# Two half-size matrix products side by side in three layers, one projection unit moved, two stage barriers removed

### What is the reference?

```python
# layer 1: forgetting attention, 8 heads of 64 (beside an mLSTM)
logits = einsum('bhqd,bhkd->bhqk', qb, k) * scale + fq[..., :, None] - F[..., None, :]
p = softmax(where(causal, logits, -inf)); o = einsum('bhqk,bhkd->bhqd', p, v)
# layer 2: SSD, 8 heads of 64, state 128, two groups (beside a pooling branch)
cb = einsum('bclgn,bcsgn->bgcls', cm, bm)
y  = einsum('bgcls,bgecls,bcsgep->bclgep', cb, exp(segsum(a)), x)     # times silu(z), then rms norm
# layer 3: gated delta rule (8 heads of 128) and sparse attention (8 heads of 128, 2 key heads)
gk = gk * rsqrt(sum(gk * gk) + EPS)                                    # per head
score = einsum("bqh,bqhs->bqs", iw, relu(einsum("bqhd,bsd->bqhs", iq, ik)))   # 8 index heads of 64
keep the top 128 keys of each query;  o = softmax over those keys;  z gates the delta rule's output
```

### What was edited?

In layers 1 and 2 the steps are put in pairs of two heads. Layer 1's logits of the two heads use 64 rows of the array each, and its values and those of layer 2 fill 64 columns each, into the two halves of one bank; the padded buffers and the memsets that cleared them are gone. The steps wait longer for their operands (logits four steps ahead, values seven; in the SSD five), with more buffers. In the SSD the z units end earlier and eight parts of the output projection are put into slots 27 to 34. In layer 3 the index scores are made in pairs by rows, the eight sums for the key norm in pairs by columns (two partial sums, added by VectorE), z2a has five units and z2b three, both barriers are dropped, and only the second step of the sparse attention waits for the masks. The diff is cut to its core.

```diff
-    ("small2", 1), ("iq", 4), ("dq", 8), ("dk", 2), ("dv", 2), ("gateb", 8), ("z2a", 4), ("z2b", 4),
+    ("small2", 1), ("iq", 4), ("dq", 8), ("dk", 2), ("dv", 2), ("gateb", 8), ("z2a", 5), ("z2b", 3),
...
-        def stage_end(eng, mine, name):
-            mine.mark("stage", name)
-            eng.wait_ge(tensor_out, tensor_at.find("stage", name))
-            eng.wait_ge(scalar_out, scalar_at.find("stage", name))
-            eng.wait_ge(vector_out, vector_at.find("stage", name))
-            eng.wait_ge(gpsimd_out, gpsimd_at.find("stage", name))
...
-        fq, fk = arena[:, 36:40, :], arena[:, 40:48, :]
-        fv = arena[:, 48:56, :].rearrange("p (t a) n -> p t (a n)", a=2).rearrange("p t (h d) -> p t h d", h=FOX_HEADS)
+        fq, fk, fv = arena[:, 36:40, :], arena[:, 40:44, :], arena[:, 48:52, :]
...
-        xpad = arena[:, 36:44, :].rearrange("p (t a) n -> p t (a n)", a=2).rearrange("p t (h d) -> p t h d", h=SSM_HEADS)
+        xv = arena[:, 36:40, :]
...
-                          q=xbc[:, 6 + h // 4, j * P:], v=xpad[:, j, h, :], num=h // 2 % 2, first=j == 0 and h % 2 == 0,
+                          q=xbc[:, 6 + h // 4, j * P:], v=xv[:, j, 64 * h:64 * h + 64], num=h // 2 % 2, first=j == 0, side=slice(64 * (h % 2), 64 * (h % 2) + 64),
...
-                          last=j == TILES - 1 and h % 2 == 1, out=h // 2)
-                     for h in range(SSM_HEADS) for j in range(TILES)]
-        SSM_SLOTS = len(ssm_steps) + 2
+                          last=j == TILES - 1, out=h // 2)
+                     for c in range(SSM_HEADS // 2) for j in range(TILES) for h in (2 * c, 2 * c + 1)]
+        SSM_SLOTS = len(ssm_steps) + 5
...
-            return arena[:, 47 + n % 3, 0:SEQ - ssm_steps[n]["j"] * P]
+            return arena[:, (40, 41, 42, 43, 47, 48, 49, 54)[n % 8], 0:SEQ - ssm_steps[n]["j"] * P]
...
-        Z_STEP = 7
...
+        Z_STEP = 6
...
-        fox_steps = [dict(w=(i + 1) * P, q=fq[:, h // 2, i * P:(i + 1) * P], k=fk[:, h, 0:(i + 1) * P],
-                          more=[(spread_rows(0, h), parts(0, 1)[0:72, 0:(i + 1) * P], 0, (i + 1) * P), (idb[:], mqb[:], i * P, (i + 1) * P)],
-                          v=[fv[:, j, h, :] for j in range(i + 1)], ob=c % 2, oc=i * P, start=h % 2 == 0, stop=h % 2 == 1,
-                          claim=i == 0 and h % 2 == 0, last=i == TILES - 1 and h % 2 == 1, o=c, dst=4 + c)
-                     for c in range(4) for i in range(TILES) for h in (2 * c, 2 * c + 1)]
...
+        def fox_tiles(c):
+            return range(TILES) if c < 3 else range(TILES - 1, -1, -1)
+        fox_steps = [dict(w=(i + 1) * P, q=fq[64 * e:64 * e + 64, c, i * P:(i + 1) * P], k=fk[64 * e:64 * e + 64, c, 0:(i + 1) * P],
+                          more=[(spread_rows(0, 2 * c + e), parts(0, 1)[0:72, 0:(i + 1) * P], 0, (i + 1) * P), (idb[:], mqb[:], i * P, (i + 1) * P)],
+                          v=[fv[:, j, 128 * c + 64 * e:128 * c + 64 * e + 64] for j in range(i + 1)], ob=1, oc=i * P, side=slice(64 * e, 64 * e + 64),
+                          claim=i == fox_tiles(c)[0], last=i == fox_tiles(c)[-1] and e == 1, o=c, dst=4 + c)
+                     for c in range(4) for i in fox_tiles(c) for e in (0, 1)]
...
-        PER_STEP = (2, 1, 0, 1)
+        PER_STEP = (1, 1, 0, 1)
...
+            st["ps"], st["ts"], st["lb"] = arena[:, 24 + n % 8, :], arena[:, 44 + n % 4, :], (2, 3, 4, 0)[n % 4]
...
-                    if n >= 2:
-                        k, st = n - 2, ssm_steps[n - 2]
+                    if n % 2 and n >= 5:
+                        pair = [(n - 5, ssm_steps[n - 5]), (n - 4, ssm_steps[n - 4])]
+                        st = pair[0][1]
                         if st["first"]:
                             claim(st["num"])
                             pe.wait_ge(vector_out, vector_at.find("xp", st["out"]))
-                        pe.wait_ge(vector_out, vector_at.find("ssd", "p", k))
-                        m = nc.tensor.matmul(bank[st["num"]][:, st["j"] * P:], st["v"], ssm_p(k), start=st["first"], stop=st["last"])
-                        m.then_inc(tensor_out, tensor_at.next("ssd", "pv", k))
+                        for k, st in pair:
+                            pe.wait_ge(vector_out, vector_at.find("ssd", "p", k))
+                        for k, st in pair:
+                            m = nc.tensor.matmul(bank[st["num"]][st["side"], st["j"] * P:], st["v"], ssm_p(k), start=st["first"], stop=st["last"])
+                        m.then_inc(tensor_out, tensor_at.next("ssd", "pv", n - 4))
+                        tensor_at.mark("ssd", "pv", n - 5)
                         if st["last"]:
                             reader[st["num"]] = (VECTOR, ("ssd", "fin", st["out"]))
                     for j, k in z_pieces.get(n, ())[1:]:
                         z_piece(j, k)
                     if n in square_sum:
                         add_squares(square_sum[n])
-                    if n >= SSM_SLOTS - 2:
-                        for half in (0, 1):
-                            out1_part(n - SSM_SLOTS + 2, 3, half)
+                    if 27 <= n < 35:
+                        out1_part((n - 27) // 2, 3, (n - 27) % 2)
...
-            def head_sum(name, k, sq):
-                if k % 8 == 0:
+            def head_sums(k):
+                if k == 0:
                     claim(4)
-                pe.wait_ge(scalar_out, scalar_at.find(name, "sq", k))
-                m = nc.tensor.matmul(bank[4][0:8, :], pick(k % 8), sq, start=k % 8 == 0, stop=k % 8 == 7)
-                m.then_inc(tensor_out, tensor_at.next(name, "sum", k))
-                reader[4] = (SCALAR, (name, "root", k // 8))
+                pe.wait_ge(scalar_out, scalar_at.find("l2", "sq", k + 1))
+                for e in range(2):
+                    m = nc.tensor.matmul(bank[4][32 * e:32 * e + 8, :], pick(k + e), arena[:, 48 + (k + e + 2) % 3, :], start=k == 0, stop=k == 6)
+                m.then_inc(tensor_out, tensor_at.next("l2", "sum", k + 1))
+                tensor_at.mark("l2", "sum", k)
+                reader[4] = (VECTOR, ("l2", "sums", 0))
...
+                        if n == 1:
+                            pe.wait_ge(vector_out, vector_at.find("masks"))
...
+            def paired_attention(between):
+                N = len(fox_steps)
+                for n in range(N + 6):
+                    if 4 <= n < N + 4:
+                        k, st = n - 4, fox_steps[n - 4]
+                        b = 5 + k % 2
+                        claim(b)
+                        pe.wait_ge(vector_out, vector_at.find("fox", "p", k))
+                        for j in range(st["w"] // P):
+                            m = nc.tensor.transpose(bank[b][:, j * P:(j + 1) * P], st["ps"][:, j * P:(j + 1) * P], ident)
+                        m.then_inc(tensor_out, tensor_at.next("fox", "t", k))
+                        reader[b] = (SCALAR, ("fox", "pt", k))
+                    if n % 2 == 0 and n < N:
+                        if n % 8 == 0:
+                            pe.wait_ge(vector_out, vector_at.find("read", "fq", n // 8))
+                            pe.wait_ge(scalar_out, scalar_at.find("read", "fk", n // 8))
+                        pair = [(x, fox_steps[x]) for x in (n, n + 1)]
+                        for x, st in pair:
+                            claim(st["lb"])
+                        for x, st in pair:
+                            nc.tensor.matmul(bank[st["lb"]][:, 0:st["w"]], st["q"], st["k"], start=True, stop=False)
+                        for x, st in pair:
+                            for y, (l, r, c0, c1) in enumerate(st["more"]):
+                                m = nc.tensor.matmul(bank[st["lb"]][:, c0:c1], l, r, start=False, stop=y == len(st["more"]) - 1)
+                            m.then_inc(tensor_out, tensor_at.next("fox", "logits", x))
+                            reader[st["lb"]] = (SCALAR, ("fox", "exp", x))
+                    if n % 2 and n >= 7:
+                        pair = [(n - 7, fox_steps[n - 7]), (n - 6, fox_steps[n - 6])]
+                        if pair[0][1]["claim"]:
+                            claim(pair[0][1]["ob"])
+                        for k, st in pair:
+                            pe.wait_ge(scalar_out, scalar_at.find("fox", "pt", k))
+                        J = pair[0][1]["w"] // P
+                        for j in range(J):
+                            for k, st in pair:
+                                m = nc.tensor.matmul(bank[st["ob"]][st["side"], st["oc"]:st["oc"] + P], st["v"][j], st["ts"][:, j * P:(j + 1) * P], start=j == 0, stop=j == J - 1)
+                        m.then_inc(tensor_out, tensor_at.next("fox", "pv", n - 6))
+                        tensor_at.mark("fox", "pv", n - 7)
+                        if pair[1][1]["last"]:
+                            reader[pair[1][1]["ob"]] = (SCALAR, ("fox", "o", pair[1][1]["o"]))
+                    between(n)
...
-                if n >= 32:
+                if 32 <= n < 37:
...
```

(120 more changed lines are left out.)

24 lines of the change are left out of this document (12 added, 12 removed).

### What does the profiler show before the change?

How to read it: one execution, slowest core, us unless ns; L and a number is a source line. 1 busy time by engine, 2 the same in 40 slices (tenths; PEclk the granted TensorE clock), 3 DMA queues, 4 the chain that set the end, 5 groups by cost and what they waited for, 6 DMA issues and landing times.

```text
span 2235.6 us, 26904 instructions
## 1 busy us (share of the span) xinstructions
PE 2179.1 (97%) x10728; PEld 1778.9 (80%) x10736; DVE 1301.3 (58%) x1993; ACT 922.0 (41%) x1552; POOL 101.8 (5%) x125
## 2 busy tenths in 40 slices
PE   8999999999999999999999999999999999999998
PEld 7867788888888668888888887777787878888887
DVE  6355476556346757655544528756687756555534
ACT  4135553334235455333433623344445544333431
POOL 1000030000000002200000000000001310000000
PEclk9999999999999999999999999999999999999999
DMA  5212123333323203333332322202222012333332
GB/s 200 89 57 76 61 86 99 95 96 112 104 66 108 62 29 115 102 95 94 117 100 76 104 76 66 76 29 76 86 75 67 1 38 86 94 94 100 117 94 76
DMA packets 50668, 189.82 MB, mean 85 GB/s; under 512 B 5617, under 2 KB 5617, under 8 KB 49777
## 3 DMA queue, kind: packets, MB, share of 16 engines
q1 hardware_dynamic: 50544, 188.11, 26.9%
HBM read 185.99 MB, written 2.10 MB: 84 GB/s over the span
## 4 chain that ended last, share of the span: by engine, by line
PE 88%; DVE 6%; ACT 2%; issue 1%; DMA 1%; SPq 0%; POOL 0%; DVEq 0%; ACTq 0%; POOLq 0%
PE bank L383 26%; PE bank L384 25%; PE bank L385 25%; PE bank L892 2%; PE bank L675 2%; DMA ring<-stream 1%; PE bank L653 1%; PE bank L511 1%; DVE small L1729 1%; ACT whi L1066 1%; PE bank L664 1%; PE bank L866 1%; PE bank L591 1%; DVE arena L1756 1%; DVE wlo L1703 0%
## 5 line engine op out<-in xcount | busy, mean ns | idle before, releaser
L383 PE MATMUL bank<-xs,whi 128*128 128x512 f32 (+2 forms) x1992 | 772.8, 388 | 9.4 <-DVE xs L2051 7.4
L385 PE MATMUL bank<-xs,wlo 128*128 128x512 f32 (+2 forms) x1992 | 751.8, 377 | 0.0
L384 PE MATMUL bank<-xs,whi 128*128 128x512 f32 (+2 forms) x1992 | 751.7, 377 | 0.0
L1703 DVE TENSOR_TENSOR wlo<-ring,whi 128x1024 fp32r<-128x1024 f32 x333 | 416.2, 1252 | 305.3 <-ACT whi L1066 305.1
L1066 ACT ACTIVATE whi<-ring 128x1024 fp32r<-128x1024 f32 x333 | 350.3, 1053 | 270.4 <-DMA ring<-stream 268.1
L383 PEld LDWEIGHTS bank<-xs,whi 128*128 128x128 f32 x1992 | 376.8, 189 | 89.7 <-DVE wlo L1703 8.1
L385 PEld LDWEIGHTS bank<-xs,wlo 128*128 128x128 f32 x1992 | 376.5, 189 | 69.7
L384 PEld LDWEIGHTS bank<-xs,whi 128*128 128x128 f32 x1992 | 377.1, 189 | 68.0 <-issue 3.3
L383 PE MATMUL bank<-whi,xs 128*128 128x512 f32 (+1 forms) x808 | 315.6, 391 | 5.9 <-DVE wlo L1703 5.9
L384 PE MATMUL bank<-wlo,xs 128*128 128x512 f32 (+1 forms) x808 | 312.6, 387 | 0.0
L385 PE MATMUL bank<-whi,xs 128*128 128x512 f32 (+1 forms) x808 | 312.5, 387 | 0.0
(11 more groups left out here) (331 smaller groups left out, 1912.0 us busy)
## 6 DMA issues: line engine op xcount, KB each, us to landing
ring<-stream SPq DMA_DIRECT2D x333, 512.0 KB, 3.6
arena<-gains SPq DMA_DIRECT2D x5, 1024.0 KB, 5.6
arena<-xt SPq DMA_DIRECT2D x4, 512.0 KB, 6.7
arena<-xn SPq DMA_DIRECT2D x1, 2048.0 KB, 7.7
out<-arena SPq DMA_DIRECT2D x4, 512.0 KB, 2.6
con<-consts SPq DMA_DIRECT2D x1, 744.0 KB, 11.5
arena<-brow SPq DMA_DIRECT2D x1, 512.0 KB, 12.1
par<-params SPq DMA_DIRECT2D x1, 407.5 KB, 8.5
```

The lines of the kernel that those rows point to most:

```text
L383: nc.tensor.matmul(out, ah, bh, start=first, stop=False)
L384: nc.tensor.matmul(out, ah, bl, start=False, stop=False)
L385: return nc.tensor.matmul(out, al, bh, start=False, stop=last)
L1703: V.tensor_tensor(wlo[:, v % SLOTS, :], ring[:, v % SLOTS, :], whi[:, v % SLOTS, :], ALU.subtract).then_inc(wlo_done, 1)
```

### How long did it take before?

| | |
|---|---|
| median of three executions | 2238.71 us (2234.99 to 2239.01) |
| the profiled execution | 2237.39 us, span 2235.6 us |
| TensorE matmuls, weight loads | 2179.1 us (97% of the span), 1778.9 us (80%) |
| VectorE, ScalarE, GpSimd | 1301.3 us (58%), 922.0 us (41%), 101.8 us (5%) |
| chain that ended last | TensorE 88%, VectorE 6%, ScalarE 2% |
| layer 1 attention, 175 to 265 us | TensorE 9.4 to 9.9 of every 10 us in its middle, 8.3 in its last 10 |
| SSD of layer 2, 765 to 825 us | TensorE 10.0 of 10 us up to 805, then 8.7 and 7.6 |

### What was expected?

TensorE was taken to bound every stage touched. Pairs 28.7 us, fifth z unit 5.3, barriers about 2 and SSD end about 3 made 39 us; less 6 us for shape changes and other engines, 33 us: 2206 us, range 2192 to 2226.

### Faster or slower?

Run time stayed within half a per cent, down by 0.42%.

| | before | after |
|---|---|---|
| median | 2236.71 us, 6 executions | 2226.82 us, 6 executions (2226.26 to 2230.39) |
| ratio, 95% interval | 1 | 0.9958 (0.9948 to 0.9968) |
| span of the profiled execution | 2235.6 us | 2225.0 us |
| TensorE busy, idle (span less busy) | 2179.1, 56.5 us | 2158.2, 66.8 us |

The change is faster by 9.9 us, 0.42%; the forecast was 33 us. In the two traces TensorE's work fell by 20.9 us and its idle time rose by 10.3 us.

The account below looks back on a forecast made before the run.

Parts of the forecast that it names:

- 57.5 us of layer 1's logits and values, the SSD's values and the key-norm sums: Layers 1 to 3, paired products: if two half-size products run at once, half of 57.5 us goes, 28.7 us.
- 6 us were set against the sum: All 52 pairs: 6 us taken for two array shape changes each and for steps where other engines become the limit.
- as long as VectorE and ScalarE follow: Every changed stage: TensorE bounds it, so time off its program comes off the end if VectorE and ScalarE follow.
- the SSD's end was to give back 3 us: SSD end: longer pipeline and earlier output parts give back about 3 us; TensorE idled 1.28 and 1.70 us for operands.
- The fifth z unit was to be hidden beside the top-k: Layer 3: the unit fills 5.3 us of TensorE time freed beside the top-k; the sparse attention loses 5.3 us.
- The index scores were left out of the forecast's sum: Layer 3, beside the top-k: pairing index scores frees 7.7 us of TensorE, but VectorE keeps the stage's length.
- Dropping both barriers was to give 2 us: Layer 3: TensorE was busy 3.13 of 5 us after the barrier; dropping both should give about 2 us.
- The strongest other side: All 52 pairs: halves do not overlap, 0.35 us each adds 18 us, 10 us gains remain, about 2247 us; slower: 0.05.

### Why was the forecast three times too large?

The direction was right, the size wrong: 2206 us forecast, range 2192 to 2226, 2226.8 measured. The main cause: TensorE's work fell by only 20.9 us (busy 2179.1 to 2158.2), and 10.3 us of that came back as idle time (56.5 to 66.8), because the new order made waits. With three of these waits taken out together the kernel took 2218.6 us, 8.2 us less (5.8 by the ratios to the kernel before); with the two halves of layer 1's pairs issued one after the other, 2239.3, 12.5 us more. So the pairs are worth much, and waits ate a large part of it.

**Of the 57.5 us of layer 1's logits and values, the SSD's values and the key-norm sums, half was to go.** The halves do run at once, but a visit to them (the turn to half-size products, the products, the turn back) has a fixed price: for the SSD's values, halved by columns, 0.25 us at 512, 256 and 128 columns alike, for layer 1's logits, halved by rows, 0.29 at 512. A pair of value products of 512 columns costs 1.11 us where two full-size products cost 1.72; at 128 columns 0.46 against 0.43, a loss. The 57.5 us (measured 58.7 before) fell to 39.2 in the pairs' own lines, by 19.5 us and not 28.7, and the turns into them, 0.09 us each, are counted with the instruction ahead. With four steps to a visit and not two, the SSD's value products fell from 11.8 to 9.9 us (0.7 of it by a visit no longer run at a slow clock), and two pairs in one visit again paid 0.25: the price is the visit's. The Trainium skill, in "TensorEngine Tiling (Array Packing)", section "Key Properties", says that a change of tiling mode drains TensorE while tiles work independently. The trace fits both: a fixed price for each turn, and 1.06 us for two logits products side by side that one by one take 1.06 each. The draining itself is not seen in it.

**6 us were set against the sum, for the changes of shape, "which no row prices", and for the other engines' limits.** This is the term that was mis-sized. 48 visits in layers 1 and 2 alone come to 12 us at 0.25, and the idle time that the new order added is 10.3. And a row did price the turn, if lower: the key-norm sums of the kernel before were already narrow, 8 columns wide, and in its timeline of TensorE

```profile
1526.35 0.39 PE L385 MATMUL bank<-xs,wlo 128*128 128x512 f32 x1
1526.67 1.02 PE L630 MATMUL bank<-arena,con 128*8 128x512 f32 x2
1527.62 0.50 PE L383 MATMUL bank<-xs,whi 128*128 128x512 f32 x1
```

the product ahead takes 0.32 and not 0.23 us, the sum 0.95 and not 0.86: 0.18 us for a turn. That is also why halving the number of turns took these sums from 7.6 to 3.9 us, the one place where a pair gave its full half.

**Time off TensorE's program was to come off the end, "as long as VectorE and ScalarE follow", and the SSD's end was to give back 3 us.** They did not follow, and this step failed outright: the lead over the kernel before was 4.5 us on entry to layer 2 and 4.4 on exit. The value products saved 5.4 us, less 16 turns into them, 1.4 us. But the parts of the output projection moved into late slots of the SSD wait 4.86 us for their first operand, which ScalarE and VectorE make late in their own order, and a later wait for a weight split grew from 2.34 to 5.05 us. All waits of TensorE from 755 to 850 us came to 7.3 us before and 12.2 after. TensorE runs at half clock for 5 us behind the first wait, but the kernel before lost as much to its clock at the same place (0.67 and 0.65 from 815 to 825 us). That the moved parts are missing as work during the second wait is argued from the two timelines, not shown. Splitting the operands earlier shortened layer 2 by 3.2 us in its trace; the kernel took 2224.3 us, 2.5 less, which its spread does not set apart. In layer 1 all four pairs of heads share one value bank, since logits took the other, and TensorE waited 4.3 us for ScalarE's copies. After the longest of these waits, 1.6 us, the granted clock was 0.66 from 250 to 255 us. With the copy first in its slot the clock stayed at 1.00 there, layer 1 was 3.6 us shorter in its trace, and the kernel took 2224.2 us, 2.7 less, again with overlapping intervals.

**The fifth z unit was to be hidden beside the top-k, for 5.3 us.** It is worth nothing: with four units the kernel took 2226.7 us. TensorE is full beside the top-k (20.00 of 20 us) before and after, so a unit moved there only changes its place. What layer 3 won, some 6 us, comes from other items. TensorE's work fell by 4.6 us in the index scores and by 3.8 in the sums, but both gave part of it back as waits. From the first index score to the next projection it is 12.4 us for 15.2, with 1.8 of waits in it, mostly for ScalarE to read the scores. And the two partial sums have to be copied and added, so that VectorE makes the factors of the key norm one unit later: TensorE waits 2.2 us for them, which it did not before, and the granted clock is then 0.68 from 1585 to 1590 us (1.00 before). No run took this wait out. The index scores were left out of the forecast's sum, since VectorE was taken to hold the stage's length; that this gain came unforecast is luck, and without it the miss would be larger.

**Dropping both barriers was to give 2 us.** This was not tried alone. The idle 0.78 and 0.93 us at the two barriers are gone in the trace; a wait of 1.69 us in the first steps of the sparse attention, 1.86 before, stays. Behind it the granted clock is 0.70 from 1435 to 1440 us, where the kernel before kept 1.00.

**The strongest other side**, halves that do not overlap and 0.35 us for each pair's changes of shape, was half wrong: the run with the halves one after the other, 12.5 us slower, shows how much their overlap gives. Its price, an estimate, was nearer to the measured 0.25 to 0.29 us than the forecast's 6 us for 52 pairs.

### What carries over to other kernels?

Price a half-size pair as half plus a fixed turn, take a first size of the turn from any narrow product that the trace already has (0.18 us here, 0.25 to 0.29 for the pairs), and put several pairs behind one turn; a float32 value pair alone among full-size products saved 0.61 us at 512 columns and 0.18 at 256, and lost 0.03 at 128. When TensorE gets faster, go along its program and ask of each operand how early the other engines make it in their own order. The averages do not show it: VectorE and ScalarE were busy 58% and 41% of the span, but at the SSD's end ScalarE was busy 4.97 of 5 us while TensorE waited. Work moved between two stretches that are both full on the same engine gains nothing.

### What did the runs show of the hardware?

A lone product on half of the rows (64 x 128 weights, 512 columns, float32) between products of other shapes took 1.06 us, longer than one on all rows at 0.86, and as long as two side by side, 1.06. In the key-norm sums a narrow product of 8 columns took 0.95 us, and two of them in separate columns of the array 0.96. By the end of 4.86 us of waiting TensorE's granted clock had fallen from 1.00 to 0.50 (from 2.4 to 1.2 GHz), products then starting 0.43 us apart and not 0.23, so that the wait cost more than its own length. A slow clock stood behind shorter waits too: in the kernel before, two of 1.28 and 1.70 us close together lie ahead of 0.65 from 820 to 825 us, while one wait of 1.86 us in its sparse attention left the clock at 1.00.
